# Attention stage of a two-layer hybrid encoder step: tiles in descending order, one step of the previous tile per head, two gate products ahead of the next stage, full-row key products

**Profiler page.** The page is one execution under the profiler, slowest core; times in us unless marked ns, Lnnn a source line. Parts: engine busy times, 40 slices in busy tenths (PEclk is TensorE's granted clock), DMA queues, the critical chain, the costliest instruction groups (busy, mean ns, idle before and its releaser), DMA issues. The chain is left out here.

```text
span 1174.0 us, 16205 instructions; the slowest of 8 cores (22.7 to 1174.0 us)
## 1 busy us (share of the span) xinstructions
PE 1005.2 (86%) x5808; PEld 533.3 (45%) x5808; DVE 783.1 (67%) x1575; ACT 505.5 (43%) x958; POOL 321.9 (27%) x484
## 2 busy tenths in 40 slices
PE   4779879999999998798888989878999597997865
PEld 3544324444555555354444544434555233544432
DVE  4857867769878785668476565424566468996742
ACT  5636838851344341456345344313434352111632
POOL 2820015414544443133200000003333302423331
PEclk8999989999999999587979999989999798998889
DMA  6612113510000200433220222126423232111430
GB/s 202 179 59 72 37 56 103 164 46 27 10 10 9 81 1 1 128 104 93 91 99 1 76 78 95 59 93 208 129 97 101 66 103 78 53 37 63 148 100 20
DMA packets 52388, 93.27 MB, mean 79 GB/s; under 512 B 8400, under 2 KB 18128, under 8 KB 52048
## 3 DMA queue, kind: packets, MB, share of 16 engines
q1 hardware_dynamic: 51888, 92.11, 24.9%
q10 hardware_dynamic: 416, 0.09, 0.0%
HBM read 74.88 MB, written 17.30 MB: 79 GB/s over the span
## 5 line engine op out<-in xcount | busy, mean ns | idle before, releaser
L372 PE MATMUL PS<-W,H 128*128 128x512 f16 (+1 forms) x2856 | 637.1, 382 | 31.5 <-DVE U L1768 9.9
L372 PEld LDWEIGHTS PS<-W,H 128*128 128x128 f16 x2856 | 281.9, 100 | 353.7 <-issue 25.8
L1335 DVE TENSOR_SCALAR_CACHE_REDUCE KIT<-SC,cand,rank 128x384 bf16<-128x384 f32 (+4 forms) x155 | 149.0, 961 | 3.5
L344 ACT ACTIVATE W<-U,cols 128x512 f16<-128x512 f32 (+1 forms) x168 | 114.0, 709 | 16.7 <-DMA U<-w_chunks 12.4
L351 DVE SCALAR_TENSOR_TENSOR W<-U,cols,W 128x512 f16<-128x512 f32 (+1 forms) x124 | 101.1, 834 | 13.2 <-ACT W L344 13.2
L2284 DVE SCALAR_TENSOR_TENSOR U<-PS,U 128x512 f16<-128x512 f32 (+3 forms) x112 | 62.8, 571 | 43.5 <-ACT U L2168 43.1
L2168 ACT ACTIVATE U<-PS 128x512 f16<-128x512 f32 (+3 forms) x112 | 55.2, 502 | 81.9 <-PE PS L2328 81.5
L2328 PE MATMUL PS<-ident,KIT 128*128 128x128 f32 x352 | 68.9, 314 | 23.6 <-DVE H L391 11.7
L2317 PE MATMUL PS<-KP,U 128*128 128x512 f16 (+3 forms) x224 | 78.6, 398 | 3.4 <-PEq L1635 3.4
L1683 ACT ACTIVATE U<-PS 128x512 f32<-128x512 f32 x16 | 9.6, 597 | 160.2 <-PE PS L372 157.0
L1722 POOL TENSOR_TENSOR U<-U,cosT 128x1024 f32<-128x1024 f32 (+1 forms) x16 | 30.1, 1879 | 166.3 <-DVE U L1768 166.3
(11 more groups left out here) (189 smaller groups left out, 1293.2 us busy)
## 6 DMA issues: line engine op xcount, KB each, us to landing
U<-w_chunks SPq DMA_DIRECT2D x176, 256.0 KB, 3.3
U<-x_prompt SPq DMA_DIRECT2D x16, 512.0 KB, 4.1
h_spill<-U SPq DMA_DIRECT2D x8, 512.0 KB, 4.2
p_spill<-U SPq DMA_DIRECT2D x8, 512.0 KB, 5.0
U<-h_spill SPq DMA_DIRECT2D x8, 512.0 KB, 4.6
KIT<-p_spill SPq DMA_DIRECT2D x8, 512.0 KB, 5.9
U<-w_kvi SPq DMA_DIRECT2D x16, 164.0 KB, 4.5
q_spill<-U SPq DMA_DIRECT2D x9, 256.0 KB, 3.4
```

What stands on the lines that cost most here:

```text
L344: nc.scalar.activation(hi, stage, ACT.Copy, scale=gain).then_inc(S("whi"), 1)
L372: last = nc.tensor.matmul(b.ap[0:r, 0:w], H16[:, x, k, here], slot[:, y, k, 0:w], start=k == 0 and x + y == 0, stop=k == KT - 1 and x == 1)
L1335: nc.vector.tensor_scalar(MARKS[:, 0:length(t)], tile_scores(j), cand[:, j:j + 1].bitcast(f32), rank[:, j:j + 1], ALU.is_ge, ALU.add, accu ...
```

**Starting point.**

- device time, median of 3 runs: 1181.48 us (1177.13 to 1199.45)
- the profiled execution: its time, its span: 1176.23 us, 1174.0 us
- spans of cores 0, 1, 4, 5: 1174.0, 1171.7, 1135.7, 781.2 us
- their mean granted TensorE clock: 0.925, 0.918, 0.904, 0.723
- core 0 busy: PE, DVE, ACT, POOL: 1005.2, 783.1, 505.5, 321.9 us
- core 0, attention stage of layer 0: from 474 us (first QK) to 790 us (next stage's first matmul)
- core 0, attention stage of layer 1: about 1100 us to the end

**Task.**

```python
u = rms_norm(h, norm_g) @ w_in                      # q, k, v, gate, indexer q/k/w, retention q/k/v/gate
attn = dsa_attention(q, q_idx, w_idx, k_all, v_all, k_idx_all, pos)   # 8 heads of 64, 2 key/value heads, best 256 keys by the indexer's score
ret = rms_norm(retention(r_q, r_k, r_v, ret_state, pos))
mixed = concatenate([attn * silu(a_gate), ret * silu(r_gate)], axis=-1)
h = h + mixed @ w_out
gate = sigmoid(rms_norm(h, ple_norm_g) @ ple_gate)
h = h + gate * (p @ ple_proj)                       # p: per-layer input, 256 wide
# outputs: h of both streams, new k, v, indexer k of each layer, final retention state
```

**Patch.** Tiles go in descending order instead of tile 0 first (where a core has more than two); the next stage's `gate_order` descends likewise. Each step of the previous tile stands after a head of its own, NORM earlier, T0 and T1 apart. MT, T0, T1 of all tiles but the last move from P's ring to bank 1 (`BB`); in the tail, products alternate between bank 1 and bank 0 (`LB`). A TAKE (eviction) now also stands for MT, T0 and T1. The first tile's store and the third tile's load are issued before the last weights' loads. In layer 0, both gate products of the next stage's first tile run in the tail. The low half of the keys has a full 128-row copy for each key/value head (it was 64 rows).

```diff
-            KP16 = sb("KP16", [P, 3, keys_n], f16)
+            KP16 = sb("KP16", [P, 4, keys_n], f16)
...
-            gate_order = [head] + [i for i in range(n_all) if i != head]
+            gate_order = [head] + [i for i in reversed(range(n_all)) if i != head]
...
-                    return src, KP16[:, 0:2, at], [(KP16[x, 2, at], src[x, g], KP16[x, g, at], gain[x]) for g, x in enumerate(halves_)]
+                    return src, KP16[:, 0:2, at], [(KP16[:, 2:4, at], src, KP16[:, 0:2, at], gain)]
...
                         for s in range(n_all + 1):
-                            if s < n_all:
+                            if 0 < s < n_all:
                                 gate(s, 0)
                             if s >= 1:
                                 hidden(s - 1)
-                            if s < n_all:
+                            if 0 < s < n_all:
                                 gate(s, 1)
-                            else:
+                            elif s:
...
-            ORDER = [own[0]] + own[:0:-1] if n_own > 2 else own[::-1]
+            ORDER = own[::-1]
...
+            LB = Ring(bank[0:1], ring_sems[6:7])
...
-            AFTER = {0: ("MT",), 1: ("out0",), 2: ("out1",), 3: ("pp0",), 4: ("pp1", "NORM"), 6: ("T0", "T1"), 7: ("gate0",)}
-
-            FIRST, LATE = {1: ("MT",), 2: ("out0",), 4: ("out1",), 5: ("pp0",), 6: ("pp1", "NORM"), 7: ("T0", "T1")}, {0: ("gate0",), 2: ("gate1",)}
-            LAST = {0: ("gate1",)}
             if deferred:
-                AFTER = {0: ("MT",), 1: ("out0",), 2: ("out1",), 4: ("pp0",), 5: ("pp1", "NORM"), 6: ("T0", "T1")}
-                FIRST, LATE, LAST = {1: ("MT",), 2: ("out0",), 4: ("out1",), 5: ("pp0",), 6: ("pp1", "NORM"), 7: ("T0", "T1")}, {}, {}
+                AFTER = {0: ("MT",), 1: ("out0",), 2: ("out1",), 3: ("NORM",), 4: ("T0",), 5: ("T1",), 6: ("pp0",), 7: ("pp1",)}
+                FIRST, LATE, LAST = AFTER, {}, {}
+                TAIL = ("ahead0", "MT", "pp0", "out0", "out1", "NORM", "ahead1", "T0", "T1", "pp1")
+            else:
+                AFTER = {0: ("MT",), 1: ("out0",), 2: ("out1",), 3: ("NORM", "pp0"), 4: ("pp1",), 5: ("T0",), 6: ("T1",), 7: ("gate0",)}
+                FIRST = {1: ("MT",), 2: ("out0",), 3: ("pp0",), 4: ("out1",), 5: ("NORM", "pp1"), 6: ("T0",), 7: ("T1",)}
+                LATE, LAST = {0: ("gate0",), 2: ("gate1",)}, {0: ("gate1",)}
+                TAIL = ("pp0", "MT", "out0", "out1", "pp1", "NORM", "T0", "T1", "gate0", "gate1")
...
-                elif kind in ("P", "MT", "T0", "T1"):
+                elif kind == "P" or kind in ("MT", "T0", "T1") and turn[1] == n_own - 1:
                     use[turn] = rT.next()
+                elif kind in ("MT", "T0", "T1"):
+                    use[turn] = BB.next()
                 elif kind[:-1] in ("out", "gate", "pp"):
-                    use[turn] = BB.next()
+
+                    use[turn] = (BB, LB)[in_tail % 2].next()
+                    in_tail += turn[1] == n_own - 1
...
                     for i, (first, last) in enumerate(((0, 8), (8, 24), (24, n_pieces))):
+                        if i == 2 and n_own > 2:
+                            hidden_out(0)
+                            hidden_in(2)
                         for n in range(first, last):
                             load_piece(sp, n)
...
-                        if i >= 1:
+                        if i >= (2 if n_own > 2 else 1):
                             hidden_out(i - 1)
...
-                                    parts = [(q(0), KP16[:, kv, at]), (q(0)[hi_at], KP16[hi_at, 2, at])]
+                                    parts = [(q(0), KP16[:, kv, at]), (q(0), KP16[:, 2 + kv, at])]
...
+                    def gate_ahead(j):
+
+                        t = tiles[gate_order[0]]
+                        for i in range(2):
+                            filled, freed = rS.sems[i]
+                            pe.wait_ge(freed, (rS.count - i + 1) // 2)
+                        for name in ("T0", "T1"):
+                            w = use[name, ORDER.index(t)]
+                            pe.wait_ge(w.freed, w.n + 1)
+                        for split, count in split_to(KT * (2 + j)):
+                            pe.wait_ge(S(split), count)
+                        b = first_use(0, 5 + j)
+                        projection(layer, b, t, 10 + j, P).then_inc(b.filled, 1)
```

More of the change, by code:

```diff
@@ L470, in key_parts @@
                     src, at = heads(b.ap, 2, 2 * P)[:, :, 0:P], slice(i * P, i * P + P)
-                    halves_ = [slice(0, HD), slice(HD, 2 * HD)]
-                    return src, KP16[:, 0:2, at], [(KP16[x, 2, at], src[x, g], KP16[x, g, at], gain[x]) for g, x in enumerate(halves_)]
+                    return src, KP16[:, 0:2, at], [(KP16[:, 2:4, at], src, KP16[:, 0:2, at], gain)]
                 key_at = lambda i: PAST if sampled else i * P
@@ L794, in key_halves @@
                     src, to = heads(b.ap, 2, 2 * P)[:, :, 0:P], slice(gate_order[u] * P, gate_order[u] * P + P)
-                    halves_ = [slice(0, HD), slice(HD, 2 * HD)]
-                    return src, KP16[:, 0:2, to], [(KP16[x, 2, to], src[x, g], KP16[x, g, to], gain[x]) for g, x in enumerate(halves_)]
+                    return src, KP16[:, 0:2, to], [(KP16[:, 2:4, to], src, KP16[:, 0:2, to], gain)]
                 with nc.Block() as block:
@@ L1949, in program @@
             if n_own == 1 and not sampled:
-                needs = {"out1": 3 * KT - 4, "pp0": 3 * KT - 2, "T0": 3 * KT}
-            IN_BB = ("out0", "out1", "pp0", "pp1", "gate0", "gate1")
+                needs = {"out1": 3 * KT - 4, "pp1": 3 * KT - 2, "T0": 3 * KT}
             def select_at(m):
@@ L1970, in weights_to, with parts_of @@
                 order.extend(("W", k) for k in range(done, min(n, n_pieces)))
[L1972 to L1983, removed]
+            def parts_of(names, u):
+                for name in names:
+                    order.extend(made)
+                    made.clear()
+                    if u == 0:
+                        weights_to(needs.get(name, 0))
+                    order.append((name, u))
+                    if name != "NORM" and name[:-1] != "ahead":
+                        made.append(("TAKE", name, u))
             for g in range(LOGITS):
@@ L2018, in program @@
                     if i == 2 and n_own > 2:
-                        parts_of(LATE, 0, h)
-                    elif i >= 2 and h == 0:
-                        parts_of(LAST, i - 2, 0)
+                        parts_of(LATE.get(h, ()), 0)
+                    elif i >= 2:
+                        parts_of(LAST.get(h, ()), i - 2)
                     if i >= 1:
-                        parts_of(FIRST if i == 1 and n_own > 2 else AFTER, i - 1, h)
+                        parts_of((FIRST if i == 1 and n_own > 2 else AFTER).get(h, ()), i - 1)
                     if len(groups(ORDER[i])) == 1:
@@ L2028, in program @@
                 weights_to(n_pieces)
-                parts_of(LAST, n_own - 2, 0)
-            parts_of(AFTER, n_own - 1, *range(HEADS))
-            parts_of(LAST, n_own - 1, 0)
+                parts_of(LAST.get(0, ()), n_own - 2)
+            parts_of(TAIL, n_own - 1)
             order.extend(made)
@@ L2034, in program @@
             use = {}
+            in_tail = 0
             for turn in order:
@@ L2170, in _ @@
                             high(act, what[1])
-                        elif what[0] in ("MT", "T0", "T1"):
-                            part(*what)
                         elif what[0] == "TAKE" and what[1] != "out0":
@@ L2290, in _ @@
                             selection(dve, what[1], marks5, prefix5, selected[what[1]], what[2])
-                        elif what[0] in ("MT", "NORM", "T0", "T1"):
+                        elif what[0] == "NORM":
                             part(*what)
@@ L2301, in products @@
                         kv = h // 4
-                        hi_at = slice(HD * kv, HD * kv + HD)
                         q = lambda x: QT[j][:, 512 * x + h * P:512 * x + h * P + P]
@@ L2385, in _ @@
                             products(what[1])
+                        elif what[0][:-1] == "ahead":
+                            gate_ahead(int(what[0][-1]))
                         elif what[0] == "P":
```

**Effect.** Run time went up by 1.3%.

| | before | changed |
|---|---|---|
| device time, median of 10 runs | 1179.39 us | 1194.23 us |
| ratio, changed to before (95% interval) | | 1.0131 (1.0089 to 1.0172) |
| the profiled execution of the changed kernel: time | | 1191.5 us |
| spans of cores 0, 1, 4, 5 | 1174.0, 1171.7, 1135.7, 781.2 us | 1174.2, 1182.6, 1188.9, 779.7 us |

The kernel became 1.3% slower, and another core ends last: in the two profiled executions core 4, which had 38 us to spare, grew by 53 us, core 1 by 11 us, and core 0 not at all. Some executions run at a lower granted clock on one die or both and take longer; the ratios leave these slow ones out, the medians do not.

The account below looks back on a forecast made before the run. TensorE was taken to bound the attention stage on both long cores. Gains of 12 + 7 + 4 + 7 + 1 = 31 us, about 27 kept since gaps tend to move elsewhere, gave 1154 us, range 1133 to 1176.

Parts of the forecast that it names:

- TensorE bounds the stage: Attention stage, both long cores: TensorE busy 98.36 of 115 us on core 0; losses are idle time and half-speed stretches.
- Longest tile first gains 4 us: Start of attention: replaces the small tile's sparse half-clock work; 4 of 15 us lost counted, as tile 6's selection crowds VectorE.
- Cores 0 and 1 have the same stage, so both move together: Attention stage: core 1 has the same stage as core 0, so both should move together; no separate size given.
- 12 us less idle time: Attention stage: parting MT, T0, T1 from P's ring targets 10.0 and 3.7 us waits; earlier store, 3.6 us before pp1.
- Full-row key products cost no time: Key products with full 128-row keys: should cost no time; no gain counted in the sum.
- 7 us of clock given back: Attention stage: where gaps close, about a third of the 22.6 us half-speed loss returns, so 7 us.
- 7 us at the seam: Seam to next stage: two gate products fill most of TensorE's 8.8 us idle and 3.5 us clock loss: 7 us.
- 1 us in layer 1: Layer 1's tail: made shorter, with two banks, it gives perhaps 1 us.
- The strongest way to the slower side: Bank 1: each step waits for its predecessor's eviction, selection stalls the start, clock lost: 1190 us; slower by over 2%, 0.04.

Follow-up runs that it names:

- weights by tile: Changed kernel with only the weight-transfer schedule moved: limits taken from the schedule, transfers up to five pieces past them; 1168.48 us, ratio 0.9841 to the kernel before.

**Why the kernel became slower, and where the prediction failed.**

**The main cause is the order of the tiles.** The changed kernel takes 1.0131 of the time before; with the old order alone put back it takes 0.9706 (1152.61 us), and with the new order alone put into the kernel before, 1.0074. The last figure is small in part because core 4, which the order hurts most, had 43 us to spare there: in the medians of the runs it grew from 1138.8 to 1176.9 us, and core 0 by 9 us. In the changed kernel the order took core 4 from 1145.8 to 1190.1 us, with 5 us to spare, and core 0 up by 29 us. Why core 0 loses more beside the new steps was not tried apart. The order costs in two ways:

- *Weights held back, then in a burst (2.9%).* Two fixed limits, 8 pieces in the first tile and 24 in the first two, were fit for a short first tile. SyncE issues in program order, and between the eighth and the ninth piece stands a load that waits for the finished first tile. With the longest tile first, SyncE stood idle on core 4 from 355 to 372 us; then 16 pieces came at once in ScalarE's order ahead of an eviction, and TensorE waited 22.2 us, then 20.7 us at the second limit and 20.3 us in layer 1. Cores 0 and 1 waited about 6 us at the first limit and 15 us at the second. With limits taken from the schedule and transfers issued ahead of the wait, new order kept, these waits went (the longest behind the eviction of MT on core 4 was 1.2 us in layer 0) and the kernel took 0.9841.
- *The longest tile has nothing to hide (1.4%).* Under tile 7 the steps of another tile are free: on core 0 it takes 44.0 us with them, in the changed kernel with the old order, and 46.0 us without, in the one with the new order and the limits mended (at a clock of 0.97 and of 0.87). The first tile never has any, the last has to carry those of the one before, and tile 0 is too short to hide them. With the weights' limits mended in both orders, the old order takes 0.97 (0.9643 to 0.9757) and the new one 0.9841 (0.9791 to 0.9892). That this part is there is measured, its size only within these intervals; that it is the missing cover, and not only the crowded selection, is read from the traces.

The prediction was 1154 us, range 1133 to 1176; the kernel took 1194.23 us. Point by point:

- *TensorE bounds the stage, and what it loses is idle time and half-speed clock.* Right for cores 0 and 1: on core 0 it is busy 287.2 of 332.2 us, VectorE 188.6, and when its busy time and its half-speed stretches shrank, the stage did too.
- *Longest tile first gains 4 us, since it replaces sparse work at half clock.* This is the step that failed: the order costs 4.3% of the kernel (1.0131 against 0.9706), some 50 us, where it was to give 4. The clock did rise in the first 31 us, from 0.52 to 0.78, but the prediction read only what TensorE does in those rows. It did not ask what is tied to the length of the first tile: SyncE's queue, the two limits in the schedule (visible in the source), and the steps that have no tile to hide under. It saw that tile 6's selection would crowd VectorE (TensorE waited 4.30 us behind it), and priced it too low.
- *Cores 0 and 1 have the same stage, so both move together.* They did not quite (core 0 by 0.2 us, core 1 by 11), and core 4, 38 us behind, was left out of account. With five tiles it gets two pieces a turn where the others get one, so its burst was 16 pieces where theirs were 4, and it ended last, at 1188.9 us. A core off the critical path has to be read too, when a change touches its schedule.
- *12 us less idle time, by parting MT, T0 and T1 from P's ring and storing earlier.* The waits named did go: on core 0 with the old order back, P waits no more for the eviction of MT, T0 and T1 (11.7 us in the whole stage before), and pp1 hardly for the store. Others took their place: 8.6 us where T0 waits for the norm, since T0 now follows out1 by two heads where it was four, and 9.8 us instead of 2.2 before projections that follow the eviction of MT. In sum TensorE's idle time over the stage was 332.2 - 287.2 = 45.0 us before and 300.4 - 254.2 = 46.2 us then. With the full-row keys alone it was 321.7 - 257.6 = 64.1 us, so the other parts do take 18 us of idle time away, but idle time that a faster TensorE had laid open. The prediction did not count on that.
- *Full-row key products cost no time.* They cost none, and they bring 0.85%: alone in the kernel before they gave a ratio of 0.9915 (0.9875 to 0.9955), some 10 us. The prediction put them at nothing without looking at the pairs in the timeline: a pair of 512 columns lasts 0.70 us there, and 0.59 once both matmuls have 128 rows.
- *7 us of clock given back.* Too small. TensorE's busy time in the stage on core 0 fell by 33 us with the old order back (287.2 to 254.2), and by 30 us with the full-row keys alone (to 257.6). The key products' own group fell by 21 us over both layers; the rest goes with a higher granted clock for the same instructions, 0.92 over the stage with the keys alone and 0.94 with all but the order, from 0.88.
- *7 us at the seam, by gates ahead.* The stretch from the last V to the next stage's first transposes went from 43.6 to 39.5 us on core 0, with one pp1 more in it (2 us): about 4 to 6 us.
- *1 us in layer 1, by a shorter tail with two banks.* From the first key product to the end core 0 took 84.9 us before and 84.4 us with the old order back: as small as forecast.
- *The strongest way to the slower side: bank 1 becomes the chain, 1190 us.* The time came close by chance and the mechanism was another. With the same steps on the same bank and the old order, the kernel is 3% faster than before; the selection, named beside it, was a part.

Without the order, then, the change takes 0.9706 of the time before, and 0.97 with the weights' limits mended as well: some 35 us in either case, near the 31 us that were added up and the 27 forecast, but out of other terms, with the key products and the clock in front. That the two come so near is luck: the idle time that was counted on stayed nearly the same, and what came instead was counted as nothing or as 7 us.

TensorE over the whole attention stage of core 0 in layer 0, from the first key product to the first transposes of the next stage, in this order: before; changed; changed with the weights by tile; changed with the old tile order; before with full-row keys alone. Stretch and us first, then TensorE's busy time.

```profile
474.30:806.50 332.20, 287.19 (x1961) 153.94 (x1961) 188.55 (x432) 146.74 (x321) 39.64 (x53) 0.88 0.26 86
```

```profile
476.40:809.40 333.00, 262.45 (x1960) 158.29 (x1960) 189.32 (x432) 145.59 (x321) 42.61 (x53) 0.89 0.27 85
```

```profile
479.50:792.10 312.60, 256.19 (x1960) 154.85 (x1960) 189.85 (x432) 145.13 (x321) 40.71 (x53) 0.93 0.28 91
```

```profile
480.70:781.10 300.40, 254.17 (x1960) 153.74 (x1960) 187.40 (x432) 144.98 (x321) 40.03 (x53) 0.94 0.29 94
```

```profile
476.60:798.30 321.70, 257.63 (x1961) 154.05 (x1961) 189.19 (x432) 145.91 (x321) 39.85 (x53) 0.92 0.27 88
```

Even the slower kernel has 25 us less busy time than before; it lost them as idle time, 45.0 us before and 70.6 us in the changed kernel. In a pipeline read only by how long an engine is busy, the change would look like a gain.

What stays open: how the 1.4% divides between steps without a tile to hide under and the crowded selection, and why the order costs core 0 some 29 us in the changed kernel and 9 us in the kernel before. How much each of the new steps, the earlier norm and the gates ahead bring by themselves was not tried either.

**What to carry to other kernels.**

Before reordering the items of a pipeline, list all that is tied to an item's position: limits in the schedule, waits in the queue that issues transfers, work pressed in ahead of the second item, and the work of item n that hides under item n + 1. The first item has nothing to hide, so a short one in its place wastes least, and the work of the last but one needs an item long enough above it; here both were read from the traces. Look for every wait in a transfer queue that stands in front of transfers which do not need it; issue as many of those as there are buffers for ahead of the wait. Do the sum for each core that runs the changed code, not only for the slowest.

**What the runs showed of the hardware.**

A matmul of 128 rows followed by one of 64 costs TensorE about 0.1 us for each change between them. At full clock on core 0 a pair of 512 columns takes 0.70 us with 128 and 64 rows and 0.59 us with 128 and 128; with 384 columns, 0.59 and 0.49 us; four matmuls that change three times, 1.02 us against 0.71. With 112 such pairs on core 0 the group fell from 78.6 to 57.6 us of busy time (part of it by the clock) and the kernel by some 10 us (ratio 0.9915). The page "TensorEngine Tiling (Array Packing)" of the Trainium skill, in Key Properties, says that changing the tiling mode drains TensorE, and lists tiles of 64 rows among its modes. The trace agrees as far as it goes, with about 0.1 us more for each change; what the engine does in that time it does not show.

The sixteen transfers of 256 KB that stood in a burst on core 4 were issued within 19.20 us, five staging buffers deep, while ScalarE waited for each: 16 x 256 KB in 22 us is about 190 GB/s, beside 111 GB/s as that core's mean from 350 to 400 us.
